# A hybrid decoder layer on 8 cores: each head's keys, values and states on their own 64 partitions, and the decayed state added by VectorE

## Chip, cores and metric

The kernel runs on the 8 cores of one Trainium2 chip, one program on all cores with other data. The metric is the device time of the slowest core in microseconds (us).

## What is computed

One decoder layer for a prompt of 1024 rows and eight single-row samples, all in float32, with D = 1024. The mixer has two halves, an RWKV-7 recurrence with 8 heads of 64 and windowed attention with 8 query heads; a gated convolutional feed-forward part follows. The change touches only the recurrence and what prepares it:

```python
def _wkv_scan(r, w, k, v, kk, a, S0):
    def step(S, inp):
        r_t, w_t, k_t, v_t, kk_t, a_t = inp
        sa = jnp.einsum('bhvk,bhk->bhv', S, -kk_t)
        S = (S * w_t[:, :, None, :] + sa[..., None] * (kk_t * a_t)[:, :, None, :]
             + v_t[..., None] * k_t[:, :, None, :])
        return S, jnp.einsum('bhvk,bhk->bhv', S, r_t)
...
h = _rmsnorm(x, P['norm_pre_mix']) * (1.0 + sc1) + sh1
proj = h @ P['w_in']
y_rwkv, wkv_T, shift_T = _rwkv7(p_rwkv, shift0, wkv0, P)
...
mix = jnp.concatenate([y_rwkv, y_swa], axis=-1) @ P['w_out']
...
ff, conv_T = _conv_ffn(h2, conv0, P)
```

## The kernel before

Core c owns 128 rows of the prompt and one sample. It projects the whole prompt up to its own rows (padded in front, so that every core does the same work), since the recurrence needs keys, values and decays of all rows; queries, gates, attention, out, up and down projections are for its own rows only. Features lie on partitions; two heads (LOW: partitions 0 to 63, HIGH: 64 to 127) make a pair j of 4. The 1024 rows are cut into 16 chunks of C = 64; chunk 16 (index NCH) is the sample.

The order of TensorE's queue is written out by hand and the other engines follow it with semaphores:

- **SEQ** (L118) holds nine full projections P0 to P8 of eight steps each (L567, 24 matmuls of 128x342), for the decay and rate inputs and then, pair by pair, keys and values. Between the steps stand small jobs (L101): D and A (decay and rate, L583), N (norms of the keys, L594), V (L589: the values of a pair turned so that rows lie on partitions, nine transposes of 128 columns), lm (L531: two units per pair, eight chunks each; per chunk the 64x64 products of keys with rates, in all four combinations of row half and output half), and ada, the modulation (L499).
- ScalarE and VectorE take each job's result: ScalarE scales the keys into BK (L1117, one instruction per head), VectorE multiplies them (L1458, L1466), scales by the decays and writes the rates into AM (`keys_scaled`, L1468), and masks one half of each lm unit into AM (`lm_out`, L1487). The values go out to DRAM (`vt_dram`, L1319, GpSimd's queue).
- **POST** (L132) holds eleven small projections for the core's own rows (L670), the last value turning V3, lm units 6 and 7, the levels y1, x1, y2, w2 of a blocked triangular inverse (L611, 32x32 tiles, its result in UW), the reads of keys (rbk, L674), attention (scores, probabilities, values), and `keys_turned` (L745): 17 groups of four transposes turn BK into BKT through banks 6 and 7, each copied out by ScalarE (`keys_out`, L1184). There ScalarE also issues eight transfers (L1193) that bring the values back from DRAM into SAV. A group waits for the copy of the group two before it. Then come the bonus (L764) and the gate (L773).
- **The state chain** (L860 to L916). SAV holds for each chunk and pair a tile of 128x128 values: for head LOW the columns LOW, with the state in rows 0 to 63 and the values in rows 64 to 127 (for HIGH the other way round; sa later takes the place of the state). So one matmul with 128 rows contracts state and values together. Pairs are treated as two groups g. Per chunk TensorE runs `chain_rhs` (L840, AM against SAV), `chain_before` (L847, the identity against the state: the old state put into the accumulator), `chain_sa` (L879, UW against the right side RH that ScalarE copied, L1228) and `chain_state` (L855, BKT against SAV, added on top). ScalarE copies sa of the head LOW (L1231), VectorE that of HIGH (L1680), and `chain_state` waits for both. VectorE multiplies the new state by the chunk's decay DC per head (L1687) into the next SAV. The last three chunks are also read by the core's own queries (L830, L834), and VectorE adds the two parts into OO (L1662, L1663). The sample's chunk runs ahead of chunk 0 in bank 6 and 7.
- Behind the chain come the group norm (L937), the out projection (L928), up (L979) and down (L989). SyncE streams the weights; most up tiles only start once OO is complete (L462), since they lie where the chain's tiles are.

The lines that set the order of a chunk:

```python
            for c in range(NCH):
                chain_rhs(c, 0)
                chain_before(c, 0)
                chain_rhs(c, 1)
                chain_sa(c, 0)
                chain_before(c, 1)
                chain_sa(c, 1)
                for g in range(2):
                    chain_state(c, g)
```

## Time and profile before

| | us |
|---|---|
| median of 3 runs | 581.56 |
| lowest, highest | 580.71, 584.77 |
| profiled execution | 581.53 |
| its span on the slowest core (core 1), first to last instruction | 579.7 |
| spans of the 8 cores | 571.7 to 579.7 |
| TensorE busy in the span | 490.4 (85%) |
| VectorE, ScalarE, GpSimd busy | 282.3, 210.1, 83.1 |

All times below are of core 1, in microseconds from the start of its span. PE is TensorE's matmuls, PEld its weight loads, DVE VectorE, ACT ScalarE, POOL GpSimd. The stages are: start and modulation to 72, full projections to about 236, levels, own rows and attention to 356, the state chain to 419, out projection to 450, up and down to the end.

A float32 matmul shows as two records; a float32 transpose as one. In a timeline a row merges instructions of one line that follow each other; "x8" counts records. The bracket behind a row is how long the engine sat idle before it and what ended that.

### The profile page before, as it was taken

The page shows a single profiled execution, that of the slowest core. Times are in us where ns is not written, and L with a number is a line of the kernel's source. Part 1 is how long each engine was busy: PE and PEld are TensorE (multiplying, and loading weights), DVE is VectorE, ACT ScalarE, POOL GpSimd, SP SyncE. Part 2 cuts the span into 40 slices and gives each one's busy share as a digit, 9 for nine tenths or more (in the row PEclk, how much of TensorE's full clock was granted, in tenths as well). Part 3 has the DMA queues.
Part 4 walks back from the last instruction along what each step waited for, and adds up shares of the span by engine and source line. Part 5 has one row for each costly group of instructions (what it writes and reads, how often), then busy time and mean ns, then how long its engine had stood idle before and what let it go on. Part 6 is the DMA issues. An engine that isn't in the chain of part 4 may idle for free.

```text
span 579.7 us, 13044 instructions; the slowest of 8 cores (571.7 to 579.7 us)
## 1 busy us (share of the span) xinstructions
PE 490.4 (85%) x5650; PEld 389.4 (67%) x5650; DVE 282.3 (49%) x603; ACT 210.1 (36%) x431; POOL 83.1 (14%) x160
## 2 busy tenths in 40 slices
PE   0479899999999999847787677999796999999995
PEld 0135556656666656736676555777696999999995
DVE  2473513927937838792166443555423444443003
ACT  4430135435437347300313473333233344443001
POOL 2000000011932813883000000000000000000000
PEclk9979999999999999988767678999897899999998
DMA  8999181560561452520000057600089999898801
GB/s 236 320 346 312 53 278 70 183 201 21 181 218 39 147 148 52 178 102 3 7 4 3 19 93 165 226 4 3 5 200 321 317 336 289 304 297 268 313 1 38
DMA packets 39368, 91.35 MB, mean 158 GB/s; under 512 B 17728, under 2 KB 19008, under 8 KB 38672
## 3 DMA queue, kind: packets, MB, share of 16 engines
q1 hardware_dynamic: 29680, 86.00, 46.4%
q10 hardware_dynamic: 8832, 2.23, 2.3%
q0 software_dynamic: 800, 2.29, 1.1%
q8 instruction: 45, 0.74, 0.6%
q14 instruction: 11, 0.09, 0.0%
HBM read 84.19 MB, written 6.33 MB: 156 GB/s over the span
## 4 chain that ended last, share of the span: by engine, by line
PE 73%; DVE 11%; ACT 6%; issue 4%; DMA 3%; SPq 2%; ACTq 0%; DVEq 0%
PE ps L567 19%; PE ps L979 14%; PE ps L989 7%; PE ps L670 3%; DMA ada_first<-ada 3%; PE ps L499 3%; PE ps L583 3%; PE ps L840 2%; PE ps L641 2%; PE ps L928 2%; PE ps L847 2%; PE ps L879 2%; SPq L468 2%; PE ps L855 2%; DVE SAV L1687 2%
## 5 line engine op out<-in xcount | busy, mean ns | idle before, releaser
L567 PE MATMUL ps<-XS,raw 128*128 128x342 f32 x432 | 134.6, 462 | 2.4 <-ACT XS L1041 2.4
L567 PEld LDWEIGHTS ps<-XS,raw 128*128 128x128 f32 x432 | 81.6, 194 | 47.5 <-issue 10.3
L979 PE MATMUL ps<-HX,raw_late 128*128 128x132 f32 x400 | 45.5, 276 | 0.0
L979 PEld LDWEIGHTS ps<-HX,raw_late 128*128 128x128 f32 x400 | 45.2, 190 | 0.0
L415 POOL TENSOR_TENSOR dtmp<-DA 128x14 f32<-128x14 f32 (+6 forms) x56 | 35.5, 635 | 4.4
L1754 DVE SCALAR_TENSOR_TENSOR Z<-UALL,par,Z 128x132 f32<-128x132 f32 x44 | 15.7, 356 | 40.0 <-ACT Z L1269 40.0
L670 PE MATMUL ps<-XS,raw 128*128 128x134 f32 (+1 forms) x176 | 29.7, 331 | 5.9 <-issue 3.6
L670 PEld LDWEIGHTS ps<-XS,raw 128*128 128x128 f32 x176 | 26.9, 219 | 7.6 <-issue 6.3
L1268 ACT ACTIVATE UALL<-ps 128x132 f32<-128x132 f32 x44 | 12.4, 281 | 50.0 <-PE ps L979 50.0
L417 POOL TENSOR_TENSOR DA<-DA,dtmp 128x14 f32<-128x14 f32 (+6 forms) x56 | 24.0, 429 | 4.4
L989 PE MATMUL ps<-GX,raw_late 128*128 128x132 f32 x208 | 23.8, 277 | 0.8 <-ACT Z L1269 0.8
L989 PEld LDWEIGHTS ps<-GX,raw_late 128*128 128x128 f32 x208 | 23.6, 190 | 1.0 <-issue 1.0
L979 PE MATMUL ps<-HX,raw_early 128*128 128x132 f32 x176 | 22.0, 289 | 2.5 <-DVE HX L1742 2.5
L979 PEld LDWEIGHTS ps<-HX,raw_early 128*128 128x128 f32 x176 | 21.6, 203 | 2.7 <-issue 2.7
L514 PE MATMUL ps<-F,cst 128*128 128x342 f32 x6 | 3.8, 798 | 22.7 <-DVE F L1369 22.7
L1228 ACT ACTIVATE RH<-ps 128x128 f32<-128x128 f32 x32 | 8.9, 277 | 34.2 <-PE ps L840 34.2
L1680 DVE COPY SAV<-ps 64x128 f32<-64x128 f32 x32 | 9.4, 295 | 24.3 <-PE ps L879 24.3
L1494 DVE TENSOR_TENSOR AM<-ps,cst 64x512 f32<-64x512 f32 x16 | 11.0, 689 | 20.5 <-PE ps L544 20.4
L1761 DVE TENSOR_TENSOR FO<-ps,gate 128x2 f32<-128x2 f32 (+5 forms) x6 | 1.8, 336 | 38.2 <-ACT SQ L1276 38.2
L1269 ACT ACTIVATE Z<-ps,par 128x132 f32<-128x132 f32 x44 | 20.0, 456 | 0.0
L1687 DVE TENSOR_TENSOR SAV<-ps,DC 64x128 f32<-64x128 f32 x60 | 17.3, 289 | 3.7 <-PE ps L855 2.8
L641 PE MATMUL ps<-XB,UW 32*32 32x32 f32 x512 | 7.1, 226 | 13.6 <-DVE XB L1524 13.6
(302 smaller groups left out, 907.8 us busy)
## 6 DMA issues: line engine op xcount, KB each, us to landing
raw_late<-up SPq DMA_DIRECT2D x25, 512.0 KB, 8.5
raw<-w_in SPq DMA_DIRECT2D x20, 512.0 KB, 4.5
raw_own<-ada SPq DMA_DIRECT2D x19, 512.0 KB, 6.4
ada_first<-ada SPq DMA_DIRECT2D x16, 512.0 KB, 18.5
raw<-ada SPq DMA_DIRECT2D x13, 512.0 KB, 6.6
raw_late<-down SPq DMA_DIRECT2D x13, 512.0 KB, 5.0
raw_early<-up SPq DMA_DIRECT2D x11, 512.0 KB, 9.4
XS<-xT SPq DMA_DIRECT2D x4, 1026.0 KB, 11.4
```

What stands on the lines that cost most here:

```text
L415: link(engine.tensor_tensor(product, x[:, q + 1:BLK, q:q + 1].broadcast_to([P, rows, q]), x[:, q:q + 1, 0:q].broadcast_to([P, rows, q]), A ...
L417: ins = engine.tensor_tensor(x[:, q + 1:BLK, 0:q], x[:, q + 1:BLK, 0:q], product, ALU.add)
L499: mm = nc.tensor.matmul(ps[q, ada_bank(g), :], cTs[:, k], raw_slot(m)[:, 512 * x:512 * (x + 1)], start=(k < 4), stop=(k >= 4))
L567: mm = nc.tensor.matmul(ps[:, b + t, 0:SL], raw_slot(m)[:, k * P:(k + 1) * P], XS[:, k, SLICES[t]], start=(k == 0), stop=(k == KD - 1))
L583: mm = nc.tensor.matmul(ps[:, b + t, 0:SL], lora[:, "DA".index(kind), n * P:(n + 1) * P], WD[:, SLICES[t]], start=True, stop=True)
L641: mm = nc.tensor.matmul(out[rows, c], stationary, moving[rows, c], start=True, stop=True, tile_position=(rows.start, rows.start))
L670: mm = nc.tensor.matmul(ps[:, small_bank(i), 0:n], raw_slot(m)[:, k * P:(k + 1) * P], XS[:, k, W - n:W], start=(k == 0), stop=(k == KD - 1))
L979: mm = nc.tensor.matmul(ps[:, i % 8, 0:NF], raw_slot(m)[:, k * P:(k + 1) * P], HX[:, k], start=(k == 0), stop=(k == KD - 1))
L989: mm = nc.tensor.matmul(ps[:, n, 0:NF], raw_slot(m)[:, n * P:(n + 1) * P], GX[:, i], start=(i == 0), stop=(i == FC - 1))
L1269: nc.scalar.activation(Z[:, n % 2, side], src, ACT.Identity, bias=param("ffn_conv_b", c), scale=param("ffn_conv_w", 2 * 2 * FC + c)).then_ ...
L1687: ins = V.tensor_tensor(dst, by_pair(4 + g, h, 2), DC[h, own, c:c + 1].broadcast_to([HD, 2, HD]), ALU.mult)
L1754: link(V.scalar_tensor_tensor(z, UALL[:, c, 1:NF + 1], param("ffn_conv_w", 2 * FC + c), z, ALU.mult, ALU.add))
```

## The change

- Keys, values, states and sa of a head stay on the head's own 64 partitions. AM (128 rows per head) is split into A (rates) and M (masked products), SAV into VV (values), ST (state), SA (sa) and SK. BK's key kinds are RATE and PLAIN at the same place for both heads, so ScalarE's and VectorE's instructions cover all 128 partitions at once.
- Every matmul of these steps has 64 rows and 64 columns of stationary data, on the head's own quadrant. lm units, value turnings, key turnings and the reads of keys are built of such matmuls with the identity of 64 in place of a transpose; the turned values go to DRAM in rows of 4,352 bytes and come back in four transfers, issued at key group 8.
- In the chain the contraction over state and values is two matmuls into one accumulator. The parts with values need no state: `chain_values(c + 1, g)` puts M times VV into the right side's bank after the state matmuls of chunk c, and `chain_before` puts the plain keys times VV into the state's bank. The identity matmuls of the 16 chunks are gone (the sample keeps them): VectorE makes the new state with scalar_tensor_tensor, the accumulator times the decay plus SK, one instruction per pair, and SK is the state times the next chunk's decay, one product per chunk. VectorE alone copies sa for pairs 0 and 1, ScalarE alone for 2 and 3.
- Reads of the own rows are summed in the accumulator, so that VectorE only copies them to OO. GpSimd no longer builds RTZ, the copy of the queries with zeros for the other head.

The diff, cut to its core:

```diff
...
-        (SAV,), _ = place([("SAV", [P, NJ, NC, P], F32)], BK_AT)
...
+        (VV, SA, SAs, SK), at = place([("VV", [P, NJ, NC, HD], F32)] + [(n, [P, NJ, HD], F32) for n in ("SA", "SAs", "SK")], BK_AT)
...
-                    for h, own in enumerate(HEADS):
-                        for key, x, rows in ((rate_key(h), 0, own), (plain_key(h), 1, HEADS[1 - h])):
-                            mm = nc.tensor.matmul(ps[rows, lm_bank(u) + x, c * C:c * C + C], BK[own, j, c0 + c, key],
-                                                  AM[j][own, c0 + c, h], start=True, stop=True, tile_position=(own.start, rows.start))
+                    for x in (RATE, PLAIN):
+                        for h in HEADS:
+                            mm = nc.tensor.matmul(ps[h, lm_bank(u) + x, c * C:c * C + C], BK[h, j, c0 + c, x], A[j][h, c0 + c], start=True, stop=True)
...
-                        nc.tensor.transpose(ps[:, b + x // 3, x % 3 * P:x % 3 * P + P], VX[:, x * P:x * P + P], ident)
-                    mm = nc.tensor.transpose(ps[0:C, b + 2, 2 * P:3 * P], VX[:, T:T + C], ident)
+                    for c in range(NC):
+                        for h in HEADS:
+                            mm = nc.tensor.matmul(ps[h, b + c // 8, c % 8 * C:c % 8 * C + C], VX[h, c * C:c * C + C], ident[h, h], start=True, stop=True)
...
+                            mm = nc.tensor.matmul(ps[h, 4 + j % 2, x * NO + o:x * NO + o + n], BK[h, j, c, x], RT[h, j, o:o + n], start=True, stop=True)
                 mm.then_inc(s("rbk_mm"), 1)
...
+                for i in range(8):
+                    j, c = divmod(4 * g + i // 2, NC)
+                    for h in HEADS:
+                        mm = nc.tensor.matmul(ps[h, 6 + g % 2, i * HD:(i + 1) * HD], BK[h, j, c, i % 2], ident[h, h], start=True, stop=True)
                 mm.then_inc(s("bkt_mm"), 1)
...
+            def times(bank, stationary, moving, js, at=0, opens=False, closes=False, width=HD):
+                for j in js:
                     for h in HEADS:
-                        mm = nc.tensor.matmul(ps[h, bank, at:at + HD], ident[h, h], SAV[h, j, c, h], start=(j == pairs[0]), stop=False)
+                        mm = nc.tensor.matmul(ps[h, bank, at:at + width], stationary(h, j), moving(h, j), start=(opens and j == js[0]),
+                                              stop=(closes and j == js[-1]))
                     at += HD
                 return mm
...
+            def values_seen(bank, js, c):
+                return times(bank, lambda h, j: M[j][h, c], lambda h, j: VV[h, j, c], js, opens=True)
...
+            def right_side(bank, js, c, S, opens=False):
+                return times(bank, lambda h, j: A[j][h, c], lambda h, j: S[h, j], js, opens=opens, closes=True)
...
+            def values_kept(bank, js, c, at=0, opens=True):
+                return times(bank, lambda h, j: BKT[h, j, c, PLAIN], lambda h, j: VV[h, j, c], js, at, opens=opens)
...
+            def states_changed(bank, js, c, SA, at=0):
+                return times(bank, lambda h, j: BKT[h, j, c, RATE], lambda h, j: SA[h, j], js, at, closes=True)
...
+            def reads_begun(bank, js, c, o, n, S):
+                times(bank, lambda h, j: S[h, j], lambda h, j: RT[h, j, o:o + n], js, opens=True, width=n)
+                return times(bank, lambda h, j: VV[h, j, c], lambda h, j: RBK[h, j, PLAIN, o:o + n], js, width=n)
...
+            def reads_ended(bank, js, c, o, n, SA):
+                return times(bank, lambda h, j: SA[h, j], lambda h, j: RBK[h, j, RATE, o:o + n], js, closes=True, width=n)
...
             def chain_rhs(c, g):
-                pe.wait_ge(s("state_out"), 2 * c + g + 1)
+                if c >= 1:
+                    pe.wait_ge(s("state_out"), 2 * c + g - 1)
+                right_side(g, pairs_of(g), c, ST).then_inc(s("rhs_mm"), 1)
...
+            def chain_before(c, g):
+                values_kept(4 + g, pairs_of(g), c)
...
-                mm.then_inc(s("sa_mm"), 1)
+                times(2 + g, lambda h, j: UW[j][h, c], lambda h, j: RH[h, g, j % 2 * C:j % 2 * C + C], pairs_of(g), opens=True, closes=True
+                      ).then_inc(s("sa_mm"), 1)
+            def chain_values(c, g):
+                if c < NCH:
+                    values_seen(g, pairs_of(g), c)
             def chain_state(c, g):
-                pe.wait_ge(s("sa_low"), 2 * c + g + 1)
-                pe.wait_ge(s("sa_high"), 2 * c + g + 1)
-                states_changed(4 + g, pairs_of(g), c).then_inc(s("state_mm"), 1)
+                pe.wait_ge(s(("sa_even", "sa_odd")[g]), c + 1)
+                states_changed(4 + g, pairs_of(g), c, SA).then_inc(s("state_mm"), 1)
                 if c >= NCH - 3:
                     o, n = READS[c - NCH + 3][1:3]
...
+                chain_values(c + 1, 0)
+                chain_state(c, 1)
+                chain_values(c + 1, 1)
                 if c == 0:
-                    pe.wait_ge(s("sample_sa"), 2)
-                    states_changed(6, range(NJ), NCH, NJ * HD)
-                    for j, h in eight:
-                        mm = read_chunk(7, j, h, j * C, NCH, o, n)
-                    mm.then_inc(s("sample_mm"), 1)
...
-                    ins.then_inc(s("k_scale"), 1)
+                    nc.scalar.activation(BK[:, n, NCH, PLAIN, 0:1], F1[:, T:T + 1], ACT.Identity, **how)
+                    nc.scalar.activation(BK[:, n, 0:NCH, PLAIN], F1[:, 0:T].rearrange("p (c t) -> p c t", t=C), ACT.Identity, **how
+                                         ).then_inc(s("k_scale"), 1)
...
-                        act.wait_ge(s("v_spill"), 32 * NJ)
-                        for own, d in ((HIGH, LOW), (LOW, HIGH)):
-                            nc.scalar.dma_start(SAV[own, j, :, d], pair_rows[:, j * NC:(j + 1) * NC, d]).then_inc(s("values_in"), 16)
+                if g == 2 * NC // 4:
+                    act.wait_ge(s("v_spill"), 16 * NJ)
+                    act.wait_ge(s("rbk_mm"), 2)
+                    for j in range(NJ):
+                        nc.scalar.dma_start(VV[:, j], vt_dram[j].rearrange("p (c d) -> p c d", d=HD)).then_inc(s("values_in"), 16)
...
+                act.wait_ge(s("sa_mm"), 2 * c + 2)
+                nc.scalar.activation(SA[:, 2:4], by_pair(3, 2), ACT.Copy).then_inc(s("sa_odd"), 1)
             nc.scalar.preload_act_table_set(LOG_EXP)
...
-            pool.wait_ge(s("v_spill"), 32 * NJ)
-            link(nc.gpsimd.memset(RTZ[:], 0.0))
-            link(nc.gpsimd.tensor_tensor(RT[:], RX[:, 0:4], Eo[:], ALU.mult))
-            link(nc.gpsimd.tensor_copy(RTZ[LOW, :, 0], RT[LOW]))
-            nc.gpsimd.tensor_copy(RTZ[HIGH, :, 1], RT[HIGH]).then_inc(s("rtz_ready"), 1)
...
-                for h, r in enumerate(HEADS):
-                    V.tensor_tensor(BK[r, j, NCH, rate_key(h), 0:1], F1[r, T:T + 1], F3[r, T:T + 1], ALU.mult)
-                    link(V.tensor_tensor(BK[r, j, 0:NCH, rate_key(h)], chunks(F1[r]), chunks(F3[r]), ALU.mult))
+                V.tensor_tensor(BK[:, j, NCH, RATE, 0:1], F1[:, T:T + 1], F3[:, T:T + 1], ALU.mult)
+                link(V.tensor_tensor(BK[:, j, 0:NCH, RATE], chunks(F1), chunks(F3), ALU.mult))
...
-                ins.then_inc(s("am_out"), 1)
+                V.tensor_tensor(M[j][:, c0:c0 + UNIT], src, after, ALU.mult).then_inc(s("am_out"), 1)
...
             half_of = const("blocks")
...
-                V.tensor_tensor(OO[:, own, cols], b, OO[:, own, cols], ALU.add).then_inc(s("oo_out"), 1)
+                a = ps[:, bank, 0:(own.stop - own.start) * C].rearrange("p (j t) -> p j t", t=C)[:, :, src]
+                V.tensor_copy(OO[:, own, cols], a).then_inc(s("oo_out"), 1)
...
             dve.wait_ge(s("bkt_mm"), NC)
...
+            link(V.memset(SK[:], 0.0))
             for c in range(NCH):
-                for g in range(2):
...
+                dve.wait_ge(s("sa_mm"), 2 * c + 1)
+                V.tensor_copy(SA[:, 0:2], by_pair(2, 2)).then_inc(s("sa_even"), 1)
                 for g, own in enumerate(pairs):
                     dve.wait_ge(s("state_mm"), 2 * c + g + 1)
-                    for h in HEADS:
-                        dst = SAV[h, own, c + 1, h] if c + 1 < NCH else ST[h, own]
-                        ins = V.tensor_tensor(dst, by_pair(4 + g, h, 2), DC[h, own, c:c + 1].broadcast_to([HD, 2, HD]), ALU.mult)
+                    for j in (own.start, own.start + 1):
+                        ins = V.scalar_tensor_tensor(ST[:, j], by_pair(4 + g, 2)[:, j % 2], DC[:, j, c:c + 1], SK[:, j], ALU.mult, ALU.add)
                     ins.then_inc(s("state_out"), 1)
+                if c + 1 < NCH:
+                    dve.wait_ge(s("state_out"), 2 * c + 2)
+                    link(V.tensor_tensor(SK[:], ST[:], DC[:, :, c + 1:c + 2].broadcast_to([P, NJ, HD]), ALU.mult))
...
```

## Rows read from the trace of the kernel before

**Rows 1.** Busy time by stage; the last columns are PEclk, DMA share, GB/s
```profile
72.00:236.00 164.00, 159.31 (x1035) 101.22 (x1036) 101.25 (x173) 81.73 (x97) 50.67 (x78) 1.00 0.43 142
258.00:356.00 98.00, 70.79 (x1784) 61.43 (x1784) 44.06 (x95) 34.67 (x75) 8.98 (x31) 0.75 0.16 29
324.00:341.00 17.00, 12.49 (x107) 10.13 (x108) 8.06 (x21) 10.23 (x26) 0.00 (x0) 0.51 0.24 49
362.00:418.00 56.00, 49.51 (x1096) 41.25 (x1095) 29.80 (x107) 17.70 (x61) 0.00 (x0) 0.97 0.18 62
```

**Rows 2.** Timeline of one steady chunk: start, us, engine, line, operation
```profile
382.95 0.45 PE L840 MATMUL ps<-SAV,AM 128*64 128x64 f32 x8 [0.21 <-DVE SAV L1687]
...
383.33 0.45 PE L847 MATMUL ps<-SAV,cst 64*64 64x64 f32 x8
...
384.37 0.40 PE L847 MATMUL ps<-SAV,cst 64*64 64x64 f32 x8
...
384.58 0.29 DVE L1680 COPY SAV<-ps 64x128 f32<-64x128 f32 x1 [1.07 <-PE ps L879]
384.60 0.40 PE L879 MATMUL ps<-RH,UW 64*64 64x64 f32 x8
...
385.02 0.92 PE L855 MATMUL ps<-SAV,BKT 128*64 128x64 f32 x16
...
385.51 1.21 DVE L1687 TENSOR_TENSOR SAV<-ps,DC 64x128 f32<-64x128 f32 x4 [0.17 <-PE ps L855]
...
386.16 0.45 PE L840 MATMUL ps<-SAV,AM 128*64 128x64 f32 x8 [0.22 <-DVE SAV L1687]
```

**Rows 3.** Chain of waits through the state chain
```profile
363.22 0.28 PE ps L840 x8
...
402.22 0.40 PE ps L830 x8
...
418.79 1.33 PE ps L937 x3
```

**Rows 4.** Chain of waits in the full projections
```profile
113.80 0.87 PE ps L589 x8
...
118.24 1.09 PE ps L544 x64
```

**Rows 5.** Timeline, ScalarE and VectorE, end of the projections
```profile
218.31 1.22 ACT L1117 ACTIVATE BK<-F,oka,par 64x1024 f32<-64x1024 f32 x1
...
224.88 0.48 DVE L1509 SCALAR_TENSOR_TENSOR DA<-TE,cst,DA 128x256 f32<-128x256 f32 x1
...
253.47 1.52 DVE L1509 SCALAR_TENSOR_TENSOR DA<-TE,cst,DA 128x256 f32<-128x256 f32 x1
```

**Rows 6.** Timeline of TensorE, end of the projections and first level
```profile
236.02 1.06 PE L589 MATMUL ps<-cst,VX 128*128 128x128 f32 x8 [1.00 <-DVE VX L1439]
...
258.41 1.93 PE L641 MATMUL ps<-XB,UW 32*32 32x32 f32 x128 [8.33 <-DVE XB L1524]
```

**Rows 7.** Timeline of TensorE between the levels and the chain
```profile
312.48 1.97 PE L755 MATMUL ps<-cst,BK 128*128 128x128 f32 x8
...
324.46 1.92 PE L649 MATMUL ps<-WB,YB 32*32 32x32 f32 x64 [3.82 <-ACT YB L1145]
...
336.04 1.09 PE L755 MATMUL ps<-cst,BK 128*128 128x128 f32 x4 [4.04 <-ACT BKT L1186]
...
343.28 0.63 PE L755 MATMUL ps<-cst,BK 128*128 128x128 f32 x4 [1.02 <-ACT BKT L1186]
...
356.16 0.63 PE L830 MATMUL ps<-Eo,SAV 64*64 64x2 f32 x16 [1.60 <-DVE SAV L1668]
```

**Rows 8.** Timeline, ScalarE's queue: transfer issues (ACTq)
```profile
340.29 1.30 ACTq L1193 DMA_DIRECT2D SAV<-vt_dram  x2
```

**Rows 9.** Groups by line and shape, VectorE: busy us, mean ns
```profile
L1755 DVE SCALAR_TENSOR_TENSOR Z<-UALL,par,Z 128x132 f32<-128x132 f32 x44 | 15.7, 356 | 1.6
```

**Rows 10.** Timeline of TensorE, an idle time put down to issue
```profile
279.79 1.49 PE L670 MATMUL ps<-XS,raw 128*128 128x134 f32 x5 [3.58 <-issue]
```

## What the change does to the time: the prediction

> **What bounds the kernel now.** I read the busy time by stage first [rows 1]. Through the full projections (72 to 236 us) TensorE is busy for 159 of 164 us: whatever is added to its queue there moves the end. From 258 to 356 us it is busy for 71 of 98 us at a mean granted clock of 0.75, so added work can fall into a wait or onto the path. From 362 to 418 us the state chain runs: 16 chunks, each handed between TensorE, ScalarE and VectorE. Nothing behind it (out, up and down projections) is touched, and the weights of that part start when the chain ends, so it moves as one block.
>
> Next the order of instructions in one steady chunk [rows 2]. It lasts 3.21 us (382.95 to 386.16). A group is four matmuls, shown as eight records. Starts are 0.38 us apart where groups of 128 and 64 rows alternate (382.95, 383.33) and 0.23 us where two 64-row groups follow each other (384.37, 384.60): a change of tile shape costs 0.15 us. At 0.23 us, four matmuls of 64 columns run in two pairs, both heads side by side. The copies of VectorE (0.29 us, from 384.58) release the state matmuls only at 385.02, 0.15 us after their end, since these wait for two semaphores; after its four products (385.51 on, 0.30 apart) the release takes 0.05 us. The chain of waits [rows 3] gives the stretches: chunk 1 starts at 363.22, chunk 13 at 402.22, the first matmul behind the chain at 418.79. So chunks 1 to 12 take 39.0/12 = 3.25 us each, and the last three, with their reads, 16.6 us.
>
> **The change, part by part.** *What TensorE gets in the projections.* One value turning now takes 0.11 us for each of nine transposes, 0.98 us [rows 4]. It becomes 34 matmuls of 64 columns, 8.5 groups at 0.23 us = 2.0 us, and a change of tile shape on each side: +1.2 us. One lm unit takes 1.09 us for 32 matmuls because both outputs of both heads use four quadrants at once [rows 4]; afterwards each head has its own quadrant, two at a time, 8 groups = 1.87 + 0.15 us: +0.93 us. Three value turnings and five units stand before the last rate job: 3.6 + 4.7 = +8.3 us, with no cover.
>
> *The end of the projections.* Here ScalarE and VectorE are late, and the change gives them whole-tile instructions: of each pair of 1.2 us halves one goes (ScalarE's is in [rows 5]; VectorE's, as many elements, takes as long). ScalarE's half is worth 0.5 us up to the transposes; VectorE's key products are worth 1.2 us until ScalarE's exponents hold it. The last value turning, at 236.02 with TensorE waiting for VectorE [rows 6], comes 8.3 - 1.7 = 6.6 us later. It adds 1.2. Units 6 and 7 add 1.9 on TensorE, of which one saved VectorE product of 0.7 us and the overlap return 0.9: +8.8 us. GpSimd no longer fills RTZ (a memset and two copies), which now share the time of VectorE's L1509: 1.52 us there, where an undisturbed one took 0.48 [rows 5]. I take 1.8 us back for it and its neighbour. The first y1 (258.41, [rows 6]) is thus at +7.0; between nothing back and all that VectorE lost there, +6 to +9.
>
> *Keys turned.* Four transposes (0.44 us by the 0.11 above, at the 2.4 GHz level; 1.0 at 1.2, eight in 1.97 [rows 7]) become 16 matmuls, 4 groups: 0.93 us, or 1.7 at the lower level; 17 times. Groups 0 and 1 stand ahead of x1 at 312.48, at the lower level, with VectorE idle: +1.9. Groups 2 to 5 fit into the waits of 3.82 and 4.04 us before 324.46 and 336.04; without these they would cost 2 to 3 us. From group 6 on TensorE is the path. Groups 6 to 8, partly at the lower level: +2.1. ScalarE now issues four transfers at group 8 where it issued two in 1.30 us [rows 8]: its queue is held 2.6 us, behind it stand the copy of the probabilities and key copy 9, and TensorE's group 11 waits for that: +1.4. Groups 11 to 16: 6 x 0.5, four changes of shape at 0.25, less 0.6 of waits as the 1.02 at 343.28 no longer matter: +3.4. Together +6.9 (5 to 9). The key reads (rbk) have as many passes as before: +0.3. Before the chain two copies to SAV (0.6 us, TensorE waits for them at 356.16 [rows 7]) and ScalarE's last transfer issues (0.6) go: -1.2. The value transfers themselves, now four of whole rows, start 10 us ahead of need and cost nothing; their issues are priced above.
> Sum at the start of the chain: 7.0 + 1.9 + 6.9 + 0.3 - 1.2 = +14.9 us.
>
> *The chain.* A chunk now has ten groups of one shape, 2.3 us of TensorE. ScalarE's copy of the first right side fits beside the second rhs group, which waits for VectorE's second pair of products. VectorE does four scalar_tensor_tensor of 64 columns, not on the page. Bounds: 0.29 us, what a product of 128 columns took [rows 2], and 0.36, a scalar_tensor_tensor with 132 columns and a scalar per partition [rows 9]. I take 0.29, since half the columns and the scalar about cancel. With s for this price, the second rhs starts 2s after the first, the state matmuls 1.03 us later (rhs 0.23, sa to its last start 0.18, from there to VectorE's copy 0.27 as from 384.31 to 384.58, the copy 0.30, release 0.05), VectorE's products 0.2 + 0.26 us after that, and the next chunk after 2s + 0.05: 4s + 1.54 = 2.70 us, or 2.98. I take 2.75: 12 x (2.75 - 3.25) = -6.0 us. The product into SK (about 0.45 us) lies between VectorE's last state and its next copy, a gap of 0.7 us; without the gap it would add itself. *Chunks 13 to 15:* 16 groups make TensorE the bound in chunk 13 (3.8); in 14 and 15 the reads wait for the copy to OO, which stands behind SK in VectorE's queue, one wait in place of the two additions gone: 4.4 and 5.4. 13.6 against 16.6: -3.0. *Sample and chunk 0:* 26 groups, some at the lower level as now, 7.8 us against 7.1 (356.16 to 363.22): +0.7. The chain gives 8.3 us back.
>
> Net +14.9 - 8.3 = +6.6 us on the profiled execution's 581.5 us, which equals the median 581.56 to 0.1: 588.1 us.
>
> One rule speaks harder against the change. Trace: the two heads' 64-row matmuls write one bank and still make 0.23 us a group [rows 2]. The Trainium skill, page "TensorEngine Tiling (Array Packing)", section "Restrictions and Gotchas", says that different row tiles cannot access the same PSUM bank at the same time. By that rule heads would take turns; the trace does not agree. What it would give is rival 4.
>
> **Rivals.** 1. *The clock stays up* (not slower). Between 324 and 341 us the granted clock was 0.51 [rows 1], after TensorE had waited 3.8 us. The added keys fill half of such waits. If the 2.4 GHz level holds from 312 us, w2 and the scores (324.46 to the wait that begins at 332.00, less two key groups: 5.5 us [rows 7]) give back 2.8, groups 0 and 1 1.2, groups 6 to 8 2.0: 582 us. Against it: 2.7 us of wait remain. It decides if both lower stretches are gone. 2. *VectorE bounds the chunk*: s = 0.36 or SK late; 3 us a chunk give -3 instead of -6, and later reads +1: 592 us. 3. *TensorE's instructions come too late*: some 1,140 more matmuls. After dense y1 and x1 it waited for "issue", once 3.58 us [rows 10]; new key groups are less dense. Two such waits: 594 us. 4. *The heads take turns*: a group 0.47 us, ten of them 4.7 us a chunk, 16 x 1.95 = 31 us, lm, values and keys 8 x 1.9 + 4 x 2.0 + 17 x 0.93 = 39 us more: about 658 us. 5. *The added matmuls are hidden*: only half of the 15 us reach the chain, 580 to 581 us. Against it: TensorE's 97% in the projections.
>
> **How the numbers follow.** Forecast 0.52 (584 to 592), rival 1 0.19, rival 2 0.12, rival 3 0.08, rival 4 0.01, rival 5 0.08. The range runs from rival 1 less 1 us to rival 3: 581 to 594. A measurement tells about 1% from no change, 575.8 to 587.4 us. Slower: 0.29 of the forecast's 0.52, and rivals 2 to 4, 0.21: 0.50. Same: the forecast's rest 0.23, rival 1, and most of rival 5: 0.45. Faster: 0.05, if rival 5 or rival 1 go further than priced.
>
> **What would show it.** lm units of 2.0 us and value turnings of 2.0; the first y1 near 265; first chain matmul near 371; chunks 2.7 to 2.8 us apart; scalar_tensor_tensor at 0.29 us; the chain's end near 425. It is wrong if lm units keep 1.1 us, if the stretch before the chain grows by under 10 us, or chunks stay at 3.2.

## The result, and the profile after

| | median (lowest to highest) | profiled span, slowest core |
|---|---|---|
| before | 583.11 us (580.71 to 584.77) | 579.7 us |
| changed | 596.57 us (594.01 up, one run at 641.8) | 594.9 us |

The ratio of the changed kernel to the kernel before is 1.022, 95% interval 1.016 to 1.028: slower by 12.8 to 13.5 us. Forecast were +6.6 us, 588.1 us, and a range up to 594. In some executions of every kernel four or all cores show a lower granted clock and the time is some per cent longer, as in the one of 641.8 us; the ratios leave these out, and where nearly a whole set ran so (e5 to e12) the time of the kernel before in the same set stands beside.

First the busy time by stage of the changed kernel, slowest core, which answers to [rows 1] (the last three columns are PEclk, DMA share, GB/s):

```profile
73.00:241.00 168.00, 165.46 (x1189) 107.07 (x1188) 78.02 (x132) 73.34 (x80) 36.52 (x72) 1.00 0.39 131
267.00:375.00 108.00, 83.01 (x2356) 73.28 (x2356) 43.40 (x92) 35.04 (x75) 8.44 (x29) 0.72 0.11 30
375.00:436.00 61.00, 55.79 (x1546) 52.81 (x1547) 28.58 (x107) 15.76 (x52) 0.00 (x0) 0.92 0.23 75
```

TensorE has 570 records more between the first y1 (258 us before, 267 now) and the chain than in [rows 1], VectorE is busy for a little less (43.4 against 44.1 us). The mean clock is 0.72 there (before 0.75): it did not stay up.

The chain of waits of the same core, which answers to [rows 3] and [rows 4]:

```profile
116.11 2.13 PE ps L587 x68
...
121.89 2.01 PE ps L542 x64
...
356.15 1.85 ACTq L1180
...
375.37 4.46 PE ps L827 x115
379.83 3.03 issue
382.86 6.42 PE ps L827 x73
389.61 35.34 PE ps L827 x1037
...
434.43 1.16 PE ps L931 x4
```

A value turning is 2.13 us and an lm unit 2.01, as forecast. New is 3.03 us of "issue" in the chain's first chunks. A steady chunk (timeline, start, us, engine, line, operation), for [rows 2]:

```profile
391.78 0.28 PE L827 MATMUL ps<-ST,A 64*64 64x64 f32 x4
...
391.90 0.43 PE L827 MATMUL ps<-RH,UW 64*64 64x64 f32 x8
...
392.16 0.40 PE L827 MATMUL ps<-VV,BKT 64*64 64x64 f32 x8
...
392.45 0.29 DVE L1641 COPY SA<-ps 128x128 f32<-128x128 f32 x1 [0.42 <-PE ps L827]
...
392.79 0.45 PE L827 MATMUL ps<-SA,BKT 64*64 64x64 f32 x8
...
393.29 0.95 DVE L1646 SCALAR_TENSOR_TENSOR ST<-ps,DC,SK 128x64 f32<-128x64 f32 x4 [0.55 <-PE ps L827]
...
394.27 0.42 DVE L1650 TENSOR_TENSOR SK<-ST,DC 128x256 f32<-128x256 f32 x1
...
395.21 0.29 DVE L1641 COPY SA<-ps 128x128 f32<-128x128 f32 x1 [0.51 <-PE ps L827]
```

From one SA copy (392.45) to the next (395.21) it is 2.76 us, where before it was 3.21.

The slowest core alone misleads here, so I took the stages from the first matmul of each line on all eight cores (mean of eight; "start" is the time up to the first full projection, "chain" ends at the first matmul behind it, "rest" is all after it):

| profiled kernel | start | projections | y1 to chain (lowest to highest) | chain | rest |
|---|---|---|---|---|---|
| before | 37.6 | 219.4 | 97.8 (96.8 to 99.5) | 62.6 | 159.4 |
| changed | 40.1 | 225.8 | 102.2 (96.0 to 108.1) | 58.1 | 159.8 |
| e13, before, row direct | 37.6 | 219.2 | 89.1 (87.5 to 91.0) | 63.7 | 159.6 |
| e14, changed, row direct | 41.3 | 224.6 | 94.5 (91.3 to 96.9) | 56.8 | 159.3 |
| e16, chain alone, row direct | 38.7 | 218.8 | 89.4 (88.3 to 90.8) | 56.8 | 159.4 |

Before and changed alone already show it: +2.5 at the start, +6.3 in the projections, +4.4 to the chain in the mean but +8.6 from the longest to the longest, and only -4.5 in the chain. Each row is one execution.

### The profile page after: what moved, and what is told of

It reads as the page before. It is cut to its first block, busy times and chain, and to the rows that moved or that the text cites. A ratio compares the mean times of both kernels' runs of the same rounds, so it can differ in the third digit from the quotient of the medians.

```text
span 594.9 us, 15213 instructions; the slowest of 8 cores (577.6 to 594.9 us)
## 1 busy us (share of the span) xinstructions
PE 513.4 (86%) x6794; PEld 417.9 (70%) x6794; DVE 251.4 (42%) x545; ACT 199.8 (34%) x403; POOL 67.0 (11%) x153
## 4 chain that ended last, share of the span: by engine, by line
PE 78%; DVE 6%; ACT 5%; issue 4%; DMA 3%; SPq 3%; ACTq 1%; DVEq 0%
PE ps L564 20%; PE ps L973 14%; PE ps L827 9%; PE ps L983 7%; DMA ada_first<-ada 3%; PE ps L667 3%; PE ps L497 3%; PE ps L542 3%; PE ps L753 2%; PE ps L580 2%; PE ps L638 2%; PE ps L922 2%; SPq L466 2%; PE ps L587 1%; DVE TE L1477 1%
## 5 line engine op out<-in xcount | busy, mean ns | idle before, releaser
L973 PEld LDWEIGHTS ps<-HX,raw_late 128*128 128x128 f32 x400 | 46.4, 194 | 0.0
L1715 DVE SCALAR_TENSOR_TENSOR Z<-UALL,par,Z 128x132 f32<-128x132 f32 x44 | 15.6, 355 | 41.3 <-ACT Z L1254 41.3
L1253 ACT ACTIVATE UALL<-ps 128x132 f32<-128x132 f32 x44 | 12.4, 282 | 51.2 <-PE ps L973 51.2
L753 PE MATMUL ps<-cst,BK 64*64 64x64 f32 x544 | 22.8, 252 | 4.3 <-ACT BKT L1173 4.3
L753 PEld LDWEIGHTS ps<-cst,BK 64*64 64x64 f32 x544 | 21.4, 166 | 7.0 <-issue 6.8
L413 POOL TENSOR_TENSOR dtmp<-DA 128x14 f32<-128x14 f32 (+6 forms) x56 | 25.0, 447 | 4.4
L1467 DVE TENSOR_TENSOR M<-ps,cst 128x512 f32<-128x512 f32 x8 | 5.5, 692 | 45.5 <-PE ps L542 45.5
L512 PEld LDWEIGHTS ps<-F,cst 128*128 128x128 f32 x6 | 1.8, 328 | 26.4 <-issue 26.4
L1646 DVE SCALAR_TENSOR_TENSOR ST<-ps,DC,SK 128x64 f32<-128x64 f32 x64 | 15.1, 280 | 11.6 <-PE ps L827 11.3
```

The source lines that it names most:

```text
L413: link(engine.tensor_tensor(product, x[:, q + 1:BLK, q:q + 1].broadcast_to([P, rows, q]), x[:, q:q + 1, 0:q].broadcast_to([P, rows, q]), A ...
L753: mm = nc.tensor.matmul(ps[h, 6 + g % 2, i * HD:(i + 1) * HD], BK[h, j, c, i % 2], ident[h, h], start=True, stop=True)
L973: mm = nc.tensor.matmul(ps[:, i % 8, 0:NF], raw_slot(m)[:, k * P:(k + 1) * P], HX[:, k], start=(k == 0), stop=(k == KD - 1))
L1715: link(V.scalar_tensor_tensor(z, UALL[:, c, 1:NF + 1], param("ffn_conv_w", 2 * FC + c), z, ALU.mult, ALU.add))
```

## The experiments

All ratios are to the kernel before, run in the same set. Us against the changed kernel are differences of medians from two sets. By the ratios they are smaller (e1 5.4, e2 3.4, e3 8.6), and the changed kernel's own interval spans 7.5 us, so for e1 and e2 the stages carry more than the total. My theory at the start: the half-used array in lm, values and keys is the loss. Rivals: the number of instructions; a chain that does not gain.

**One part undone at a time.** e1: the lm product of the plain keys goes to the other half of the array again.

```diff
-mm = nc.tensor.matmul(ps[h, lm_bank(u) + x, ...], BK[h, j, c0 + c, x], A[j][h, c0 + c], ...)
+rows = h if x == RATE else (HIGH if h is LOW else LOW)
+mm = nc.tensor.matmul(ps[rows, lm_bank(u) + x, ...], BK[h, j, c0 + c, x], A[j][h, c0 + c], ..., tile_position=(h.start, rows.start))
-V.tensor_tensor(M[j][:, c0:c0 + UNIT], src, after, ALU.mult)
+for own, other in ((LOW, HIGH), (HIGH, LOW)):
+    V.tensor_tensor(M[j][own, c0:c0 + UNIT], src[other], after[other], ALU.mult)
```

> The changed kernel, with one part of the change undone in another way: in the lm units the product of the plain keys is written to the other head's half of the array again (four quadrants at once, same number of matmuls), and VectorE's masked copy is split into two halves that cross from one half of the partitions to the other. It computes the same result. Theory (TensorE's half-used array is what the projections lost, 0.93 us for each of eight units): a unit takes 1.09 us again instead of 2.01, six units lie ahead of the last rate, two behind it, where VectorE's second half gives back up to 0.7 us each: the first y1 comes 5.5 to 6.5 us earlier and the kernel takes 589.5 to 591.5 us where the changed one took 596.6. Rival (the loss comes from the number of instructions, or from waits that come up anyway): the number is the same here, so the time falls by less than 2 us.

Measured: 589.92 us, ratio 1.013 (1.006 to 1.020), 6.7 us less than the changed kernel; the median lies in the expected range. A unit took 1.16 us.

e2: the values as before, by nine wide transposes.

```diff
-for c in range(NC):
-    for h in HEADS: nc.tensor.matmul(ps[h, ...], VX[h, c * C:c * C + C], ident[h, h], ...)
+for x in range(T // P): nc.tensor.transpose(ps[:, ...], VX[:, x * P:x * P + P], ident)
-for j in range(NJ): nc.scalar.dma_start(VV[:, j], vt_dram[j]...)
+for own in HEADS: nc.scalar.dma_start(VV[own]..., vt_dram...[:, :, own])
```

> The changed kernel with the four value turnings and their way through DRAM as they were before: nine 128-wide transposes instead of 34 matmuls of 64 rows, three copies by ScalarE, two spills, and the values fetched by two transfers in rows of 64 words. It computes the same result. Theory: 2.13 us become 0.98, three turnings lie with no cover ahead of the last rate job and the fourth behind it: 4 x 1.15 = 4.6 us, less up to 1 us for ScalarE's third copy: 592 to 593 us. It also issues 100 fewer matmuls; rival (instruction supply): waits put down to issue fall too, from the mean of 12.2 us per core toward 9.1, and the gain is over 5.5 us.

Measured: 591.75 us, ratio 1.016 (1.013 to 1.019), 4.8 us less. The projections fell to 219.8 us, 5.9 less, but y1 to chain grew to 110.7. My own edit did a good part of that; the chain of waits of a core of e2 shows it:

```profile
349.38 0.65 ACTq L1181
350.06 5.65 ACTq L1181
```

A second transfer issue of 4,352 rows of 256 bytes held ScalarE's queue for 5.65 us, where the four issues of the changed kernel hold it for 1.85.

Each of the two brings the projections back to the 219.4 us of before. That looks as if either part alone cost nothing, but both keep what ScalarE and VectorE save. In the mean of the cores the last rate job ends 176.2 us after the first full projection before and 184.5 in the changed kernel: +8.3, as forecast "with no cover". The last value turning is at +6.7 (forecast +6.6) and the first y1 at +6.3 (+7.0). At the last rate job e1 gives back 5.8 and e2 4.6 us, together 2 more than the 8.3: no more than that was covered. At the first y1 they give back 12.4, near the 11.4 us that the forecast added on TensorE (8.3 + 1.2 + 1.9) before it took off 4.4 for the other engines. The waits of TensorE in the kernel before, 72 to 258 us, show some of what the other engines' shorter instructions return (line waited for: us, times, longest):

```profile
PE ps L670 <- ACT VX L1101: 2.3, 1, 2.3
...
PE ps L589 <- DVE VX L1439: 1.0, 1, 1.0
PE ps L594 <- ACT E L1074: 0.4, 1, 0.4
```

Of these 3.7 us the changed kernel has 1.0 left.

e3: four 128-wide transposes for a group of keys.

```diff
-for i in range(8):
-    for h in HEADS: nc.tensor.matmul(ps[h, 6 + g % 2, ...], BK[h, j, c, i % 2], ident[h, h], ...)
+for x in range(4): nc.tensor.transpose(ps[:, 6 + g % 2, ...], BK[:, j, c]..., ident)
-nc.scalar.activation(BKT..., ps[:, 6 + g % 2]..., ACT.Copy)
+nc.scalar.activation(BKT..., ps[:, 6 + g % 2]..., ACT.Copy, scale=0.0)
```

> The changed kernel with four transposes of 128 x 128 for a group of turned keys instead of 16 matmuls of 64 x 64. The turned keys are then not in the place the chain reads them from, so ScalarE's copy multiplies them by zero (the same instruction): the updates by keys are left out of the state. 204 fewer matmuls. Theory (most of the added key work from group 6 on is on the path, the rest lies in waits): the stretch from the first y1 to the chain shrinks by 4 to 7 us, to 590 to 592.5 us in all, the same gain on every core. Rival (the growth of that stretch on the slowest cores, 8 to 10 us, comes from waits for instructions and not from the key work): the mean over cores falls by under 3 us, but the spread between cores, 96 to 108 us, narrows if the supply depends on the number of instructions.

Measured: 586.36 us, ratio 1.007 (1.005 to 1.010), 10.2 us less than the changed kernel, where 4 to 6.5 were expected; the stretch fell by 3.8 us in the mean, and its spread from 12.1 us to 7.5. By shape (busy us, mean ns | idle before), e3 and then the changed kernel:

```profile
L752 PE MATMUL ps<-cst,BK 128*128 128x128 f32 x68 | 12.4, 337 | 7.5 <-ACT BKT L1172 7.5
```
```profile
L753 PE MATMUL ps<-cst,BK 64*64 64x64 f32 x544 | 22.8, 252 | 4.3 <-ACT BKT L1173 4.3
```

10.4 us of TensorE more, of which 3.2 lie in waits: about 7 us on the path. The rest of the gain may be the narrower spread of the cores; e15 below prices the same part without it.

e4: the second half of the change undone.

```diff
-values_kept(4 + g, pairs_of(g), c)
+states_before(4 + g, pairs_of(g), c, ST)
-for j in (own.start, own.start + 1): V.scalar_tensor_tensor(ST[:, j], ..., DC[:, j, c:c + 1], SK[:, j], ALU.mult, ALU.add)
+V.tensor_tensor(ST[:, own], by_pair(4 + g, 2), DC[:, own, c:c + 1].broadcast_to([P, 2, HD]), ALU.mult)
```

> The changed kernel with the second half of the change undone: the state before the chunk goes into the sum by identity matmuls (two more groups of four in a chunk), and VectorE does one product of 128 columns for a group instead of two scalar_tensor_tensor and its share of the kept tile. It computes the same result. If VectorE sets the chunk's time now (it is busy for 0.29 + 4 x 0.2 + 0.43 of 2.76 us, with its latency in the loop), a chunk gets shorter or stays: 2.5 to 2.75 us. My theory: TensorE then has twelve groups of 0.233 us, 2.8 us, and becomes the bound: 2.85 to 3.0 us for a chunk, 598 to 600 us in all. Rival (instruction supply): 128 more matmuls make waits for issue in the chain, over 3.0 us for a chunk on some cores.

Measured: a chunk takes 2.93 us on every core against 2.76, and ten of TensorE's twelve groups follow each other at 0.23; 597.08 us (598 to 600 expected), ratio 1.021 (1.013 to 1.029), no different from the changed kernel's. The kept tile is worth 0.17 us a chunk, some 2 us in all, too little to be told in the total. The other 0.28 us of the chunk's gain lie in what e4 keeps: states on the heads' own partitions, the values' matmuls ahead of time, sa copied whole by one engine. No run separates these.

**Slow instruction fetches.** In the changed kernel's slowest core TensorE stops three times inside a group of small matmuls for nothing but "issue", and its waits between 262 and 375 us are led by it:

```profile
276.56 0.89 PE L638 MATMUL ps<-YB,WB 32*32 32x32 f32 x80 [2.29 <-issue]
...
282.03 1.31 PE L638 MATMUL ps<-YB,WB 32*32 32x32 f32 x84 [2.18 <-issue]
290.69 0.70 PE L638 MATMUL ps<-YB,WB 32*32 32x32 f32 x13 [7.35 <-issue]
```
```profile
PE ps L638 <- issue: 11.8, 3, 7.3
```

GpSimd's queue at that time, and the DMA queues between 268 and 291 us (packets, MB, share of 16 engines):

```profile
275.55 0.60 POOL L1325 DMA_DIRECT2D v_row<-KVT  x1
282.88 0.55 POOL L1275 DMA_DIRECT2D VS<-cache_v  x1 [6.73 <-DMA v_row<-KVT]
283.42 0.52 POOL L1275 DMA_DIRECT2D VS<-v_row  x1
```
```profile
q0 software_dynamic: 96, 0.07, 6.4%
q8 instruction: 4, 0.07, 2.0%
```

Four packets of instructions (16 KB each) took 2.0% of 16 x 23 us = 7.4 us, 1.8 us each; two of them 2.7, where most packets in this stretch take 0.9 to 1.4. In every profile so far, before, changed and e1 to e4, all fetches over 2.1 us between the first y1 and the weights' transfers fell between 264 and 290 us, while the last value row of one core or another went to DRAM and back. (Single ones of up to 2.5 us stand in the projections, with no long wait behind them.) So I moved that row. e6, and e8 the same kernel again:

```diff
 pool.wait_ge(s("small_out"), READ_ROWS + 2)
+pool.wait_ge(s("rotated"), 5)
 nc.gpsimd.dma_start(v_row, KVT[:, 1, NK - 2:NK - 1]).then_inc(s("vrow_out"), 16)
```

> The changed kernel with one wait more: GpSimd's transfers of the last value row (v_row<-KVT, 128 elements of 4 bytes to DRAM, then the two into VS) wait until the rotations are done, 40 us later, well ahead of the attention's use of VS. In the profiles so far the instruction fetches of 16 KB took 0.9 to 1.4 us, but 2.1 to 4.3 us while these small transfers were under way on some core, and TensorE's longest waits for issue, up to 9 us, lie there. Theory (these transfers slow the fetches): no fetch over 1.8 us between 262 and 292 us, the stretch from y1 to the chain falls by 3 to 5 us in the mean and by up to 8 on the slowest core, 589 to 593 us in all. Rival (the fetches are slow there because TensorE's own demand is densest, or GpSimd's solve writes at the time): the slow fetches stay where they are and the time stays within 2 us of the changed kernel's.

The slow fetches moved with the row, to 308 to 325 us on all cores in both profiles, with none left at the old place. Two of them on one core of e6, 310 to 330 us (2.0% of 16 x 20 us, 3.2 us each):

```profile
q8 instruction: 2, 0.03, 2.0%
```

The time stayed, where 4 to 8 us less were expected: 614.9 us (e8 613.6) against 616.1 for the changed kernel beside it (e5; before 604.4). TensorE works at the new place too. On another core of e6 it waited longest:

```profile
327.58 0.73 PE L638 MATMUL ps<-YB,WB 32*32 32x32 f32 x34 [12.56 <-issue]
```

The length of the packets does not make up such a wait: the slow one here took 2.7 us and ended at 318.2, and in the changed kernel's core above the second ended at 285.9, while TensorE stood until 290.69. The wait goes with the row's round trip; what ends it, no run shows. e10 takes the round trip away, e11 the row itself (a row of the cache stands in its place, so two small rows of the attention come out wrong):

```diff
-nc.gpsimd.dma_start(v_row, KVT[:, 1, NK - 2:NK - 1]).then_inc(s("vrow_out"), 16)
-pool.wait_ge(s("vrow_out"), 16)
 dma(VS[0:P - 1], io["cache_v"][1:P], "vs_in")
-dma(VS[P - 1:P], v_row.rearrange("p o -> o p"), "vs_in")
+dma(VS[P - 1:P], KVT[:, 1, NK - 2:NK - 1], "vs_in")
```

> The changed kernel with one thing altered: the last value row goes from KVT straight into VS by one transfer between on-chip tiles, and no longer in 128 elements of 4 bytes to DRAM and back. It computes the same result. In e6 and e8 the slow instruction fetches (2.1 to 3.9 us instead of 0.9 to 1.4) moved with these transfers from 270-290 us to 308-325 us, and the time stayed, since TensorE works there too. Theory (the round trip through DRAM makes them slow): no fetch over 1.8 us before the chain, the stretch from y1 to the chain at 97 to 100 us in the mean instead of 102 to 103, its spread over cores 5 us instead of 12, and 590 to 592.5 us in all. Rival (any transfer in elements of 4 bytes does it, into a tile as well): the slow fetches stay and the time stays at 596 to 597.

> The changed kernel without the last value row in VS: another row of the cache stands in its place, so two small rows of the attention are computed with a wrong value. No transfer in elements of 4 bytes is left. If e10 shows no change, this one tells whether it is the small elements at all: then no fetch over 1.8 us and 590 to 592.5 us here, else 596 us also here, and the cause is TensorE's own demand at that place or something else that follows GpSimd's transfers. If e10 shows the gain, this one should equal it within 1 us.

No fetch over 1.8 us between 262 and 345 us in either; y1 to chain at 95.6 and 94.4 us in the mean, spread 4.6 and 4.2 us instead of 12.1. Only one execution of each can be set beside the 596.6: 585.6 and 582.6 us, less than the 590 to 592.5 expected. Elements of 4 bytes into a tile do no harm; the round trip through DRAM does. Whether the size of its elements, the write or the read back matters is not separated.

**The chain alone.** e9 leaves the preparation of before and has the chain of the change. The values' matmuls now come from the other 64 partitions (`tile_position=(rows.start, own.start)`), and move ahead of the state's (the sample's are reordered in the same way):

```diff
+chain_values(c + 1, 0)
 chain_state(c, 0)
-chain_values(c + 1, 0)
+chain_values(c + 1, 1)
 chain_state(c, 1)
-chain_values(c + 1, 1)
```

> The chain of the change on the preparation of before, as in e7_chain_alone, in another set. There its ratio to the kernel before was 600.4 / 604.4 = 0.993 with every run of the set disturbed; on the undisturbed die chunks took 2.8 to 3.1 us in the mean, the last three 2.76, 3.72 and 3.87. Theory: 576 to 579 us against 583, the chain alone worth 4 to 7 us. If the gain of the chain is not there, 581 us or more.

Measured: 603.2 us against 604.4 for the kernel before beside it, where 576 to 579 were expected, and 600.4 against 604.4 in the run ahead of it, e7: these totals don't price the chain. Chunks took 2.76 us, the last ones 2.76, 3.72 and 3.87, as in e7. So a steady chunk gains as much with the values on the other head's partitions. The next set prices it.

> The kernel before, with the last value row taken straight into VS. It computes the same result. In the profile of before the slow fetches (2.5 to 3.2 us between 265 and 281 us) are there too, with waits for issue of 2 to 9 us in a core, but its stretch from y1 to the chain differs only by 2.8 us between cores. Theory (the round trip costs every kernel): that stretch falls from 97.8 to 89 to 91 us, as in e12, and the kernel takes 574 to 577 us; then the row explains little of the loss of the change (it costs both about as much), and the key work must be the term that was priced too low. Rival (the change, with 1,140 more matmuls, suffers from slow fetches and before hardly does): the stretch stays at 96 to 98 and the time at 581 to 583; then the fetches, and not the keys, explain the part of the loss that the prediction had not got.

Measured: 575.3 us, ratio 0.983 (0.979 to 0.987). All as expected: the row costs the kernel before 10 us as well; its stretch fell to 89.1.

> The changed kernel with the row taken straight into VS, once more beside e13. In its undisturbed execution e10_row_direct took 585.6 us; 584 to 588 us. Against e13 this is the price of the change without slow fetches: 9 to 12 us if the row costs both kernels alike, 3 to 5 us if it costs the changed one more.

Measured: 584.3 us, ratio 0.998 (0.995 to 1.002). Against e13: 9.2 us (0.0157 of the set's 584). With the row it was 12.8. So the row costs the changed kernel 13.7 us, 3.6 more than the kernel before. By the intervals of these ratios 3.6 could be nothing, and 9.2 is in the range expected if the row costs both alike. The mean of the eight cores' spans scatters less: it grew by 11.4 us with the row (576.8 in the set of e1 to 588.2) and by 7.8 without (569.2 to 577.0). So some 3.6 us of the loss go with the row.

> The changed kernel with the row taken straight into VS and with the keys turned by 128 x 128 transposes, as in e3_keys_wide (ScalarE's copy multiplies by zero, so the updates by keys are left out of the state). Against e14 this is the price of the key turning without slow fetches. e3 gave 10.2 us in the slowest core's time, but only 3.8 us in the mean of the stretch from y1 to the chain of its one profile. If the key work itself is worth the 6.9 us that the prediction gave it: 4.5 to 7.5 us less than e14. If most of the 10.2 us was the spread made by slow fetches: under 4 us less.

Measured: 575.1 us, ratio 0.983 (0.979 to 0.987): keys cost 9.1 us, more than the 4.5 to 7.5 expected, and in the one profile of each the stretch falls by 6.7 us in the mean.

> The chain of the change on the preparation of before, with the row taken straight into VS, beside e13. Undisturbed cores of e12_chain_and_row had spans of 560 to 571 us. 568 to 573 us; against e13 this is what the chain alone is worth: 4 to 7 us.

Measured: 570.2 us, ratio 0.976 (0.973 to 0.978), the fastest kernel here (e12, the same in the set before, 593.2 against 604.4). Against e13 the chain is worth 0.0072 x 584 = 4.2 us (by the two intervals 1.4 to 7), against e14 the preparation costs 13.4. By stages the chain itself is 6.9 us shorter than e13's and e16 starts 1.1 us later; of the 13.4, 2.6 lie at the start, 5.8 in the projections and 5.1 from y1 to the chain.

**The weights and the first chunks.** In the changed kernel every core lost time in chunk 0 or 1, not later. One core by windows of 2 us (busy us, then PEclk, DMA share, GB/s), and the row behind its stop:

```profile
378.00:380.00 2.00, 2.00 (x67) 1.99 (x66) 1.38 (x6) 0.28 (x1) 0.00 (x0) 1.00 0.99 289
380.00:382.00 2.00, 1.61 (x49) 1.43 (x47) 1.05 (x4) 0.56 (x2) 0.00 (x0) 1.00 1.00 336
382.00:384.00 2.00, 0.00 (x0) 0.00 (x0) 0.00 (x0) 0.00 (x0) 0.00 (x0) 1.00 0.96 320
384.00:386.00 2.00, 1.73 (x32) 1.73 (x34) 0.26 (x2) 0.28 (x1) 0.00 (x0) 0.52 0.99 397
386.00:388.00 2.00, 2.00 (x49) 2.00 (x47) 1.12 (x5) 0.28 (x1) 0.00 (x0) 0.62 0.10 41
```
```profile
384.27 0.58 PE L827 MATMUL ps<-VV,BKT 64*64 64x64 f32 x5 [2.66 <-issue]
384.55 0.73 PE L827 MATMUL ps<-RH,UW 64*64 64x64 f32 x8
```

The weights of the last part load at 290 to 400 GB/s, TensorE stands still for 2.66 us in the middle of a group, and after the stop its granted clock is 0.52, the 1.2 GHz level, for some 3 us: a group of eight records takes 0.73 us instead of 0.40. Chunk 1 took 6.8 us here. e17 moves the weights:

```diff
 sp.wait_ge(s("rbk_out"), NJ)
+sp.wait_ge(s("state_out"), 16)
```

> e16_chain_and_row_again with one wait more in SyncE's queue: the weights of the last part, which now start when the value transfers have landed and run at about 300 GB/s through the first chunks of the chain, wait until eight chunks are done. In e16 the first three intervals between chunks are 3.9 to 5.8, 3.2 to 6.0 and 2.8 to 3.5 us where later ones are 2.76, on every core, and in the changed kernel chunk 1 takes 3.2 to 6.8. Theory (the chain's own fetches of instructions stand behind the weights there, TensorE waits up to 3 us and its clock falls after it): chunk 1 takes 2.8 us on at least seven cores, and an interval behind chunk 8 gets longer in its place, 4 to 7 us on most; the total is within 2 us of e16, or up to 3 us slower if the up projection has to wait. Rival (chunk 1 is long because of the clock that the wait before the chain left low, or of the sample's work): chunk 1 stays at 3.2 to 6 us.

Chunk 1 now takes 2.76 to 3.29 us on all cores (3.2 to 6.0 in e16), and the interval behind chunk 11 takes 3.4 to 6.5 instead of 2.76. The long chunk goes with the weights. Chunk 1 was to be 2.8 us on seven cores and was that on five. Two of its four executions can be compared, 572.6 and 572.8 us, 2.5 more than e16 and 4 more by the kernel before of each set: the stall was only moved.

## Why the prediction was wrong, point by point

- **The step that failed: "the chain gives 8.3 us back".** It gave 4.2 by the total (e16 against e13), 4.5 in the stages of before and changed, 6.9 in those without the row. Its steady parts held: twelve chunks at -0.45 make -5.4 for "6.0", and from chunk 12 to the end it took 14.35 us against 17.0 in the mean of the cores, -2.7 for "3.0". What it lost again: I had priced chunk 1 as a steady one, and it takes 5.4 us in the mean of the cores, 2.6 over a steady one (before 3.21, with 0.4 lost in the two chunks behind); the sample and chunk 0 took 1.4 us more, where "+0.7" was forecast. e17 shows that the long chunk goes with the weight transfers; that the changed chain suffers more from them because it uses up its instructions faster is only argued.
- **The second: "TensorE's instructions come too late", given 0.08.** Most of the miss has this form: some 3.6 us with the row's round trip and 2.6 in chunk 1. The condition that I gave for it, more matmuls, is at most a part: the waits go with the row and with the weights. I read the one wait of 3.58 us in [rows 10] as a price that both kernels pay alike, on one core; the time is that of the slowest of eight cores, and other cores had waits up to 9.1 us in the trace of before already.
- **Preparation, "+14.9 at the start of the chain": too high by 4, and a term at nothing made up for most of it.** The projections took 5.8 to 6.3 us more for "7.0", and the path up to the last rate job was as forecast. From y1 to the chain it is 5.1 (e14 against e16) for "7.9". The keys are most of it: 9.1 us by e15's total and 6.7 by its stretch, for "1.9 + 6.9" with 1.4 of issues in it. The 2.5 us at the start, ahead of any changed instruction, had no term; all profiles of kernels with the change or its chain start 0.8 to 4.4 us later in the mean of the cores, and no run isolates why. That these errors nearly cancel in the 13.4 is luck.
- **Durations: right.** lm 2.01 (forecast 2.0), values 2.13 (2.0), steady chunk 2.76 (2.75), scalar_tensor_tensor 0.28 (0.29), the product into SK 0.42 (0.45). Rival 4 fell: two heads' matmuls write their halves of one bank in 0.23 us a group, where the Trainium skill's page "TensorEngine Tiling (Array Packing)", section "Restrictions and Gotchas", says that different row tiles cannot access one bank at the same time. Rivals 1 and 2 fell by clock and chunk.

The preparation with its start cost 1.5 us less than forecast, the chain gave back 4.1 less, and the row adds 3.6: 6.2 us, from +6.6 to +12.8. All three are differences of the same four ratios, so that they add up proves nothing; each rests on its own pair of runs.

Of the rule of the Trainium skill, page "Runtime: NRT & Kernel Launch", section "Instruction fetch mechanics", that crossing a 16 KiB boundary is mostly hidden, these traces agree only with "mostly": fetches of 0.9 to 1.4 us are hidden in the steady chain, and beside those of 2 to 4 us stand waits of 2 to 12.6 us.

## What to carry to other kernels

- Giving each head its own partitions made the dependent chain faster here and every independent preparation slower, an lm unit 2.01 us on two quadrants for 1.09 on four. With the change in the chain alone and the preparation on all quadrants (and the row taken directly) the kernel took 570.2 us, 2.4% under the kernel before.
- Look for tiny transfers to DRAM beside dense stretches of small matmuls: the round trip of one of 512 bytes cost the two kernels 10 and 14 us.
- Where "issue" stands in a chain of waits, read it on every core and lay it beside the DMA queues before you price more instructions.

## What the runs showed of the hardware that I had not expected

- While 128 elements of 4 bytes go to DRAM and back (0.5 KB, 6.6 to 15.5 us to landing), instruction fetches take 2.1 to 4.3 us instead of 0.9 to 1.4 on all cores and TensorE waits up to 12.6 us, at the new place too when they are moved. The same row from tile to tile does not do it. Why, no run here shows.
- While weights came in at 290 to 400 GB/s, TensorE stood still for up to 3 us in mid-group, and its granted clock was 0.52 afterwards, at which a group took 0.73 us instead of 0.40.
- One transfer issue of 4,352 rows of 256 bytes held ScalarE's queue for 5.65 us.
